# Expert stage: half of the next chunk's gate product moved between up and down products

### Which function is being tuned?

```python
xs = t[tok].astype(w_gate.dtype)            # tokens sorted by expert, two experts per token
hid = jax.nn.silu(lax.ragged_dot(xs, w_gate, sizes)) * lax.ragged_dot(xs, w_up, sizes)
y = lax.ragged_dot(hid, w_down, sizes)      # 16 experts, D_MODEL 1024, D_FF 512
```

### What does the change do?

Four products of the gate (`gate_head`, 12 of its 24 matmuls) are made for the next chunk between the up and the down products of this one; the other half opens the next chunk. The eight transposes of the next chunk's rows stand together between gate and up products; the transposes of the hidden rows stand inside `gate_head`. The rows are split into high and low part in two halves. ScalarE's order in a chunk becomes: `next_hi(0)`, silu, `next_hi(1)`, first half of the next rows, `next_hi(2)`, second half, hidden rows, `next_hi(3)`, `next_hi(4)`, the whole result copy (1024 columns), `next_hi(5)`. VectorE has no result copy any more, and its `take` of the first half stands ahead of the product of the hidden rows.

```diff
@@ -1946,14 +1949,11 @@
 
             @block.tensor
             def _(pe):
-                def turn(k, first, until):
-
-                    if first == 0:
-                        pe.wait_ge(gathered, k * 16 + 16)
-                    for n in range(first, until):
+                def turn(k):
+                    pe.wait_ge(gathered, k * 16 + 16)
+                    for n in range(KD):
                         tr = pe.transpose(turned[:, n * P:(n + 1) * P], xg[:, n:D:KD], G.c("ident"))
-                    if until == KD:
-                        tr.then_inc(xt_p, 1)
+                    tr.then_inc(xt_p, 1)
 
                 def hid_turn(k, m):
                     pe.wait_ge(hid_done, k * 2 + (m + 2))
@@ -1962,37 +1962,55 @@
                         tr = pe.transpose(hid_turned(m)[:, n * P:(n + 1) * P], hid[:, q:FF:KF], G.c("ident"))
                     tr.then_inc(ht_p, 1)
 
-                def product(bank, hi, lo, j, col, first, last):
-
-                    w = slice(col, col + 512)
-                    pe.matmul(bank, hi, w_hi[:, j, w], start=first, stop=False)
-                    pe.matmul(bank, hi, w_lo[:, j, w], start=False, stop=False)
-                    return pe.matmul(bank, lo, w_hi[:, j, w], start=False, stop=last)
+                def product(bank, q, j):
+
+                    w, at = slice(q % 4 * FF, q % 4 * FF + 512), slice(q * P, (q + 1) * P)
+                    pe.matmul(bank, x_hi[:, at], w_hi[:, j, w], start=(q == 0), stop=False)
+                    pe.matmul(bank, x_hi[:, at], w_lo[:, j, w], start=False, stop=False)
+                    return pe.matmul(bank, x_lo[:, at], w_hi[:, j, w], start=False, stop=(q == KD - 1))
+
+                def gate(q):
+                    return product(G.ps[:, 0, :], q, q // 4)
+
+                def up(q):
+                    return product(G.ps[:, 1, :], q, 2 + q // 4)
+
+                def gate_head(e, k, between):
+
+                    pe.wait_ge(x_lo_done, k * 2 + 1)
+                    pe.wait_ge(w_lo_done, e * PIECES + 1)
+                    for q in range(4):
+                        mm = gate(q)
+                        if q in between:
+                            between[q]()
+                    mm.then_inc(g_half, 1)
 
                 for s in (u_p, xt_p, ht_p, y_p):
                     pe.sem_inc(s, 1)
-                turn(0, 0, KD)
+                turn(0)
+                gate_head(0, 0, {})
 
                 def chunk(e, k, last, final):
-                    pe.wait_ge(x_lo_done, k + 1)
+                    pe.wait_ge(x_lo_done, k * 2 + 2)
+                    pe.wait_ge(w_lo_done, e * PIECES + 2)
+                    for q in range(4, KD):
+                        mm = gate(q)
+                    mm.then_inc(g_p, 1)
+                    turn(k + 1)
                     pe.wait_ge(hid_done, k * 2 + 1)
-                    for n, done in ((0, g_p), (1, u_p)):
-                        for q in range(KD):
-                            j = 2 * n + q // 4
-                            if q % 4 == 0:
-                                pe.wait_ge(w_lo_done, e * PIECES + (j + 1))
-                            at = slice(q * P, (q + 1) * P)
-                            mm = product(G.ps[:, n, :], x_hi[:, at], x_lo[:, at], j, q % 4 * FF, q == 0, q == KD - 1)
-                            if last and q == 3:
-                                mm.then_inc(half_used, 1)
-                        mm.then_inc(done, 1)
-                    turn(k + 1, 0, 4)
-                    hid_turn(k, 0)
-                    turn(k + 1, 4, 6)
-                    hid_turn(k, 1)
-                    turn(k + 1, 6, KD)
-                    pe.wait_ge(ya, k + 1)
-                    pe.wait_ge(yd, k + 1)
+                    for q in range(KD):
+                        if q % 4 == 0:
+                            pe.wait_ge(w_lo_done, e * PIECES + (3 + q // 4))
+                        mm = up(q)
+                        if q % 4 == 3:
+                            mm.then_inc((u_half, u_p)[q // 4], 1)
+                    if last and final:
+                        hid_turn(k, 0)
+                        hid_turn(k, 1)
+                    else:
+                        pe.wait_ge(sg_done, k + 1)
+                        gate_head(e + 1 if last else e, k + 1, {1: lambda: hid_turn(k, 0), 2: lambda: hid_turn(k, 1)})
+                    pe.wait_ge(y_done, k + 1)
                     for q in range(KF):
                         j, at = 4 + q // 2, slice(q * P, (q + 1) * P)
                         if q % 2 == 0:
@@ -2008,28 +2026,25 @@
                         for h in range(2):
                             w = slice(q % 2 * D + h * 512, q % 2 * D + (h + 1) * 512)
                             mm = pe.matmul(G.ps[:, 5 + h, :], h_lo[:, at], w_hi[:, j, w], start=False, stop=(q == KF - 1))
-                            if q == KF - 1:
-                                mm.then_inc(y_p, 1)
-                        if last and q == 1:
-                            mm.then_inc(half_used, 1)
+                        if q % 2:
+                            mm.then_inc((d_half, y_p)[q // 2], 1)
 
                 for_experts(pe, chunk)
 
             @block.scalar
             def _(act):
-                def take(k):
-                    act.wait_ge(xt_p, k + 2)
-                    act.wait_ge(u_p, k + 1)
-                    act.activation(x_hi[:, :], turned, ACT.Copy).then_inc(x_hi_done, 1)
+                def take(m):
+                    act.activation(x_hi[:, x_half(m)], turned[:, x_half(m)], ACT.Copy).then_inc(x_hi_done, 1)
 
                 def split(j):
                     act.activation(w_hi[:, j, :], raw[:, j, :], ACT.Copy).then_inc(w_hi_done, 1)
 
-                act.sem_inc(ya, 1)
+                act.sem_inc(y_done, 1)
                 act.sem_inc(y_out, 16)
                 split(0)
                 act.wait_ge(xt_p, 2)
-                act.activation(x_hi[:, :], turned, ACT.Copy).then_inc(x_hi_done, 1)
+                for m in range(2):
+                    take(m)
                 for j in range(1, PIECES):
                     split(j)
 
@@ -2038,33 +2053,34 @@
 
                         if last and not final:
                             act.wait_ge(raw_in[j], e * 16 + 16)
-                            if j % 2 == 0:
-                                act.wait_ge(half_used, e * 3 + (j // 2 + 1))
-                            elif j < 5:
-                                act.wait_ge((g_p, u_p)[j // 2], k + (1 + j // 2))
-                            else:
-                                act.wait_ge(y_p, k * 2 + 3)
+                            act.wait_ge((g_half, g_p, u_half, u_p, d_half, y_p)[j], k + (1, 1, 1, 2, 1, 2)[j])
                             split(j)
 
                     act.activation(warm[:, :], G.eps[:, :], ACT.Silu)
+                    next_hi(0)
                     act.wait_ge(g_p, k + 1)
                     act.wait_ge(hid_done, k * 2 + 1)
                     act.activation(sg[:, :], G.ps[:, 0, :], ACT.Silu).then_inc(sg_done, 1)
-                    for j in range(3):
-                        next_hi(j)
-                    act.wait_ge(y_p, k * 2 + 1)
+                    next_hi(1)
+                    if not (last and final):
+                        act.wait_ge(xt_p, k + 3)
+                        act.wait_ge(u_half, k + 1)
+                        take(0)
+                    next_hi(2)
+                    if not (last and final):
+                        act.wait_ge(u_p, k + 2)
+                        take(1)
+                    act.wait_ge(y_p, k + 1)
                     for m in range(2):
                         act.wait_ge(ht_p, k * 2 + (m + 2))
                         act.activation(h_hi[:, m * HQ * P:(m + 1) * HQ * P], hid_turned(m), ACT.Copy).then_inc(h_hi_done, 1)
-                    take(k + 1)
                     next_hi(3)
                     next_hi(4)
-                    act.wait_ge(y_p, k * 2 + 3)
+                    act.wait_ge(y_p, k + 2)
                     act.wait_ge(y_out, k * 16 + 16)
-                    act.activation(y[:, 0:512], G.ps[:, 5, :], ACT.Copy).then_inc(ya, 1)
+                    act.activation(y[:, :], G.ps[:, 5:7, :].rearrange("p b n -> p (b n)"), ACT.Copy).then_inc(y_done, 1)
                     next_hi(5)
-                    act.wait_ge(ya, k + 2)
-                    act.wait_ge(yd, k + 2)
+                    act.wait_ge(y_done, k + 2)
                     dst = A.y_table.rearrange("(c p) n -> c p n", p=P)[bass.ds(k, 1)].rearrange("a p n -> p (a n)")
                     act.dma_start(dst, y[:, :]).then_inc(y_out, 16)
 
@@ -2075,18 +2091,19 @@
 
             @block.vector
             def _(dve):
-                def take(k):
-                    dve.wait_ge(x_hi_done, k + 1)
-                    dve.tensor_tensor(x_lo[:, :], turned, x_hi[:, :].bitcast(F32), ALU.subtract).then_inc(x_lo_done, 1)
+                def take(k, m):
+                    dve.wait_ge(x_hi_done, k * 2 + (m + 1))
```

(26 more changed lines are left out.)

### Where does the old version spend its time?

How to read it: one execution, slowest core, us unless ns; L and a number is a source line. 1 busy time by engine, 2 the same in 40 slices (tenths; PEclk the granted TensorE clock), 3 DMA queues, 4 the chain that set the end, 5 groups by cost and what they waited for, 6 DMA issues and landing times. The chain is left out here.

```text
span 2009.7 us, 40310 instructions
## 1 busy us (share of the span) xinstructions
PE 1754.8 (87%) x15365; PEld 1445.7 (72%) x15366; DVE 1291.0 (64%) x1849; ACT 964.7 (48%) x1499; POOL 200.3 (10%) x261
## 2 busy tenths in 40 slices
PE   3998977899897799999949998999998959999992
PEld 0898677788754688888838886888884548888882
DVE  1488354556545796896664872656664379899674
ACT  2254522333322786885544454323342257888651
POOL 0000022212100100000020000212220000000001
PEclk7999999999898899999969999999998969999996
DMA  8221094331023798897663111433002079999854
GB/s 323 73 85 45 1 363 166 129 128 54 6 114 153 311 393 355 319 399 279 235 220 115 43 45 42 142 128 97 2 3 108 32 295 383 400 404 396 334 209 167
DMA packets 113582, 376.64 MB, mean 187 GB/s; under 512 B 15178, under 2 KB 35938, under 8 KB 87846
## 3 DMA queue, kind: packets, MB, share of 16 engines
q1 hardware_dynamic: 84782, 303.86, 40.0%
q10 hardware_dynamic: 20168, 39.89, 5.1%
q0 software_dynamic: 8496, 30.94, 4.2%
HBM read 332.87 MB, written 41.78 MB: 186 GB/s over the span
## 5 line engine op out<-in xcount | busy, mean ns | idle before, releaser
L2084 DVE TENSOR_TENSOR expert_w_lo<-shared,expert_w_hi 128x2048 fp32r<-128x2048 f32 x192 | 430.4, 2284 | 46.6 <-ACT expert_w_hi L2026 45.7
L2026 ACT ACTIVATE expert_w_hi<-shared 128x2048 fp32r<-128x2048 f32 x192 | 359.6, 1909 | 44.0 <-PEq L143 39.6
L1968 PE MATMUL ps<-expert_w_hi,expert_x_hi 128*128 128x512 f32 x592 | 231.9, 392 | 6.3 <-DVE expert_x_lo L2080 6.3
L1970 PE MATMUL ps<-expert_w_hi,expert_x_lo 128*128 128x512 f32 x592 | 231.5, 391 | 0.0
L1969 PE MATMUL ps<-expert_w_lo,expert_x_hi 128*128 128x512 f32 x592 | 231.4, 391 | 0.0
L1968 PEld LDWEIGHTS ps<-expert_w_hi,expert_x_hi 128*128 128x128 f32 x592 | 111.9, 189 | 30.4 <-issue 7.1
L1970 PEld LDWEIGHTS ps<-expert_w_hi,expert_x_lo 128*128 128x128 f32 x592 | 111.8, 189 | 23.4
L1969 PEld LDWEIGHTS ps<-expert_w_lo,expert_x_hi 128*128 128x128 f32 x592 | 111.9, 189 | 23.2
L2004 PE MATMUL ps<-expert_w_hi,expert_hid_hi 128*128 128x512 f32 x296 | 118.6, 401 | 2.0 <-ACT expert_hid_hi L2058 1.1
L1127 POOL TENSOR_TENSOR mixer_NTb<-mixer_Bt,consts_sb 128x256 f32<-128x256 f32 x120 | 88.3, 758 | 285.5 <-DVE mixer_Bt L1402 222.2
L2005 PE MATMUL ps<-expert_w_lo,expert_hid_hi 128*128 128x512 f32 x296 | 115.5, 390 | 0.0
(11 more groups left out here) (372 smaller groups left out, 3668.1 us busy)
## 6 DMA issues: line engine op xcount, KB each, us to landing
shared<-in_w_up SPq DMA_DIRECT2D x64, 1024.0 KB, 8.6
shared<-in_w_down SPq DMA_DIRECT2D x64, 1024.0 KB, 8.9
shared<-in_w_gate SPq DMA_DIRECT2D x64, 1024.0 KB, 7.2
qkv<-in_w_ada SPq DMA_DIRECT2D x20, 1280.0 KB, 6.3
shared<-in_w_in SPq DMA_DIRECT2D x10, 2048.0 KB, 8.1
y_table<-expert_y ACTq DMA_DIRECT2D x37, 512.0 KB, 8.7
qkvT<-in_w_ada SPq DMA_DIRECT2D x20, 768.0 KB, 8.6
y_table<-zero ACTq DMA_DIRECT2D x1, 12800.0 KB, 52.3
```

Source lines behind the costliest of these rows:

```text
L1968: pe.matmul(bank, hi, w_hi[:, j, w], start=first, stop=False)
L1970: return pe.matmul(bank, lo, w_hi[:, j, w], start=False, stop=last)
L2026: act.activation(w_hi[:, j, :], raw[:, j, :], ACT.Copy).then_inc(w_hi_done, 1)
L2084: dve.tensor_tensor(w_lo[:, j, :], raw[:, j, :], w_hi[:, j, :].bitcast(F32), ALU.subtract).then_inc(w_lo_done, 1)
```

### How long did it take before?

| what | value |
|---|---|
| median of 3 runs (lowest to highest) | 2013.52 us (2010.44 to 2013.54) |
| profiled execution, its span | 2009.7 us |
| TensorE busy, whole span | 1754.8 us (87%) |
| VectorE busy, whole span | 1291.0 us (64%) |
| ScalarE busy, whole span | 964.7 us (48%) |
| 1700 to 1800 us (expert stage of layer 2): TensorE, VectorE, ScalarE busy | 99.02, 91.52, 82.09 us |
| same stretch: granted clock of TensorE, DMA share, rate | 1.00, 1.00, 396 GB/s |
| starts of two following result copies on ScalarE | 1735.49 and 1753.76 us, 18.27 us apart |
| low part of a chunk's rows on VectorE (128 x 1024) | 1.22 us |
| chunks in both layers (stores of `expert_y`) | 37, of which 30 are the last of an expert with another behind it |

### Did it help?

Change in run time: +3.0%.

The changed kernel takes 2072.03 us (median of 4 runs, 2070.58 to 2077.18) against 2011.98 us for the kernel before on the same chips. The ratio is 1.0304, with a 95% interval of 1.0288 to 1.032, so it is 60 us slower. The profiled execution spans 2070.8 us, against 2009.7 us before.

The account below looks back on a forecast made before the run. It took TensorE to bound the expert stage (18.27 us a chunk), and the changed kernel's loop through ScalarE to take 19.6 us: +40 us in 30 chunks, -3.5 us in seven, so 2050 us, 8 times in 10 between 2025 and 2075.

Parts of the forecast that it names:

- Table load at about 3.8 us behind the start of the result copy: On ScalarE: store issued about 1.2 us after the copy's start, then about 2.6 us of issue, table load and warm-up.
- the first split: First weight split of a chunk on ScalarE: starts about 5.3 us after the previous chunk's down products, instead of silu at 5.9.
- Rest of the loop: On TensorE after the rows are ready at 10.8 us: gate half and hidden transposes 3.2 us, down products 5.5 us.
- The splits, silu and rows in between: From first split to ready rows: split 1.9, silu 0.5, split 1.9, half the rows 0.6, low part on VectorE 0.65 us.
- 30 chunks at +1.35 us: In chunks with weight splits the loop through ScalarE closes at about 19.6 us against 18.27, +40 us in all.
- The other seven save 0.5 us each: Chunks without weight splits: the filled gap before the down products saves 0.5 us each, -3.5 us in all.
- gets relief: DMA, busy throughout before the change, was to be less pressed after it; no size given.

### Why was the prediction right, and where its terms were too small?

**Main cause.** The changed kernel is slower because TensorE waits, between the up and the down products of each chunk with weight splits, for the low part of the next rows. The half of the gate product that was pulled ahead (the early gate half) needs them there, and they come at the end of a chain on ScalarE that begins with the previous result copy: copy, store, table load, weight split, silu, weight split, rows, low part. The prediction said so, and so it is. Idle time of TensorE for these rows went from 6.3 to 70.5 us, with 2.55 us in a typical chunk, and result copies came 20.60 instead of 18.27 us apart. With a copy of 1.0 us added to ScalarE inside that chain, the waits rose to 97.6 us and the kernel took 2129.4 us; with the same copy added where ScalarE was idle, the waits stayed at 70.8 us and it took 2070.0 us, against 2072.0 with neither. With silu and so the table load of 1.28 us left out of the chain the waits fell to 30.5 us and the time to 2025.5 us. With the gate half back at the start of its chunk the waits inside the loop went away and the kernel took 2044.1 us.

**Forecast of 2050 us, measured 2072.** The measured time lies within the forecast range of 2025 to 2075 us, near its upper end, and 60 us of loss against some 37 forecast. The mechanism held; three sizes were too small.

- *Table load at about 3.8 us behind the start of the result copy (the store at 1.2, then 2.6).* Measured 4.58 us (1777.52 to 1782.10). The store was issued early, as forecast, at 1.18 us, but the table load did not follow it at the old distance: the stretch between them was 3.40 us here, 3.09 in the mean of 32, against 2.64 before. The 2.57 us of one chunk of before had been taken as fixed, and that put the first split 0.7 us too early (forecast 5.3, measured 5.98). The forecast's own words put load and warm-up into the 2.6 us, by which the split would start at 3.8 us; its 5.3 only comes out with some 1.4 us more for the two, which is what they take (1782.10 to 1783.50).
- *Rest of the loop, from the ready rows to the end of the down products: 3.2 + 5.5 us.* Measured 9.23 us from the end of the rows' low part (1788.89) to the next result copy (1798.12). The sum had left out the hand-over to the first matmul (0.15 us), the slower start after it (matmuls 0.33 us apart at first), and the 0.29 us from the start of the next matmul behind the down products to the result copy. The splits, silu and rows in between took 5.39 us, 0.16 less than forecast. Together: a loop of 20.6 us instead of 19.6.
- *No term for the clock.* Six of 35 stretches fell to 1.2 GHz for part of their length, which cost 1.6 us each, 10 us in all. None did between result copies before, nor with the gate half put back, nor with silu left out, where TensorE stood idle for 1.4 us or less in each stretch.

**"30 chunks at +1.35 us".** The forecast gave this to each chunk with weight splits. TensorE waits in just these 30, but not in all alike: behind a chunk without splits it is 19.7 us from copy to copy and not 20.6, since the table load there comes 0.9 us earlier (2.5 us behind the store's issue instead of 3.40). The typical chunk lost 2.33 us (18.27 to 20.60), not 1.35.

**"The other seven save 0.5 us each".** These are the chunks without splits. Right: such a chunk has 17.78 us, 0.49 less than 18.27. The same gap is closed in all chunks, some 17 us in all, against which the waits weigh.

**DMA "gets relief".** Its share fell from 1.00 to 0.93 between 1700 and 1800 us, in layer 2's expert stage. No engine's wait for a weight transfer shows there after the change.

**What the prediction did not see.** The transposes of the rows, moved between gate and up products, had been the filling of the gap in which the hidden rows are prepared. With the gate half put back and all else kept, the gap was as long as before (1.85 against 1.86 us), the moved transposes cost 0.8 us more elsewhere, chunks took about 19.2 us, and the kernel was 31 us slower than before. So the early gate half is at once what fills that gap better than the transposes did, and what has to wait 2.55 us for its data in the chunks with splits.

### What carries over to other kernels?

Work that is pulled ahead to fill a gap pulls its inputs ahead too: follow each of them back through the queue of the engine that makes it, up to the instruction that waits for the filled engine itself, and add up that loop; if it is longer than the filled engine's own work, the gap comes back larger, 0.5 us gained against 2.55 us waited here. ScalarE's total load said nothing (47% busy): 1.0 us more a chunk was free in one place and cost 57 us in another, some 19 us of it by the lower clock. And ask what the thing you move away had been hiding.

### What did the runs show of the hardware that had not been expected?

The clock of TensorE fell around waits that are short beside the work around them. With the change, waits of up to 2.8 us in a period of some 20 us went with half clock in 6 of 35 stretches; with 1.0 us more work in ScalarE's chain, and waits of up to 3.7 us, in 17 of 35; with silu left out, and with the gate half put back, in none. The length of the wait alone does not decide it: with the change, one of 1.84 us (ended at 886.33 us) had it and one of 2.78 us (ended at 1850.7 us) had not, and with the added copy outside the chain it was 2 of 35 with the same 70.8 us of waiting. The half clock did not begin with the wait. In the chunk shown it began about 1.5 us after TensorE had started again (864.83 against 866.3 us), in the other five between 0.2 us before and 1.5 us after that, and it lasted 3.4 us each time, in a stretch of back-to-back matmuls. The Trainium skill ("TensorE: Matmul & The Clock Gate", section "HAM oscillation — how this bites in real kernels") describes matmul blocks that begin slow after each wait for data; these runs agree that waits in a loop can bring it on, with shorter waits than in that section's example of 3 to 5 us, and not after each.

Between the store's issue and the table load of the next chunk ScalarE's queue holds loads of the loop's registers and branches. That stretch took 2.3 to 3.65 us from chunk to chunk in the changed kernel, and 2.25 to 3.6 us before. With silu left out the stretch up to the warm-up copy was still 2.89 us in the mean. It was absorbed before the change and lies in the loop after it.
